# Emitting what falls due at a projection product behind its first four matmuls

## The diff under test

The tick of a product, which emits all tokens that have fallen due, is moved from behind the product's second half to behind its first half, ahead of the `pump` in the middle. The product's own eviction is still deferred to the tick of the next product. The list's order changes in the same way for evictions, stores, convolutions and the scaling of w_o.

```diff
@@ -113,10 +113,10 @@
         p = len(self.prods)
         self.prods.append((kind, c, n, j, i, b))
         self.tl.append(("mm", p, 0))
+        self.tick()
         if kind not in ("gcE", "uE"):
             self.pump()
         self.tl.append(("mm", p, 1))
-        self.tick()
         self.defer(1, "ev", p)
```

## The program it belongs to

```python
def _layer(x, w_in, conv_w, g_attn, g_conv, w_o, ...):
    p = x @ w_in                        # [q | k | v | u | gate_b | gate_c], 512 columns each
    attn = _mixed_dilated_attention(q, k, v)     # 8 heads of 64; (window, dilation) = (128,1), (512,4), (2048,16)
    conv = gate_b * conv3(gate_c * u)            # depthwise, width 3
    mix = concat(rms(attn) * g_attn, rms(conv) * g_conv) @ w_o
    x = LN1(ALPHA * x + mix)
    return LN2(ALPHA * x + (silu(x @ w_gate) * (x @ w_up)) @ w_down)     # D_FF 2816
```

## Where the time went without the edit

| what | value |
|---|---|
| time, median of 3 runs | 3257.12 us (3248.49 to 3329.53) |
| the profiled execution's own time, its span | 3257.78 us, 3256.1 us |
| TensorE matmul busy | 3094.9 us (95%) |
| VectorE, ScalarE, GpSimd busy | 1583.7, 946.9, 1192.4 us |
| TensorE busy from 250 to 500, 500 to 750, 750 to 1000 us | 231.04, 238.81, 219.13 us |
| granted clock in the same three stretches | 1.00, 1.00, 0.96 |
| TensorE busy from 1300 to 2000 us | 700.00 us |

### Its profile

How to read it: one execution, slowest core, us unless ns; L and a number is a source line. 1 busy time by engine, 2 the same in 40 slices (tenths; PEclk the granted TensorE clock), 3 DMA queues, 4 the chain that set the end, 5 groups by cost and what they waited for, 6 DMA issues and landing times.

```text
span 3256.1 us, 53901 instructions; the slowest of 8 cores (3230.7 to 3256.1 us)
## 1 busy us (share of the span) xinstructions
PE 3094.9 (95%) x18688; PEld 1502.7 (46%) x18688; DVE 1583.7 (49%) x2459; ACT 946.9 (29%) x1248; POOL 1192.4 (37%) x857
## 2 busy tenths in 40 slices
PE   7899999999889859999999999999999999999998
PEld 3345554555444434444444444444444444444443
DVE  2137667766788743443444343434433434444333
ACT  1137766766665621111111111111111111111210
POOL 0003433323466532443433424424434344244230
PEclk9999999999999979999999999999999999999999
DMA  9998867786896555435435444353354354443532
GB/s 185 201 217 181 186 161 176 165 187 166 179 205 167 155 133 162 143 94 183 141 109 170 136 127 159 108 175 133 104 175 145 111 167 128 140 152 98 177 114 72
DMA packets 366262, 495.33 MB, mean 152 GB/s; under 512 B 174256, under 2 KB 290992, under 8 KB 363568
## 3 DMA queue, kind: packets, MB, share of 16 engines
q1 hardware_dynamic: 228224, 355.81, 35.6%
q0 software_dynamic: 55168, 83.38, 14.2%
q10 hardware_dynamic: 82608, 52.71, 6.9%
HBM read 437.29 MB, written 99.61 MB: 165 GB/s over the span
## 4 chain that ended last, share of the span: by engine, by line
PE 86%; DMA 5%; DVE 5%; issue 3%; ACT 1%; SPq 1%; POOL 0%; DVEq 0%; ACTq 0%; POOLq 0%
PE ps L884 37%; PE ps L896 19%; PE ps L927 13%; PE ps L857 7%; PE ps L985 5%; PE ps L955 3%; PE ps L924 3%; DMA qs<-a_st 1%; DVE a_PT L1356 1%; DMA a_win<-w_in 1%; DVE a_yst L1315 1%; DMA ys<-a_yst 1%; ACT a_PT L1092 1%; DVE a_At L1376 1%; SPq L1591 1%
## 5 line engine op out<-in xcount | busy, mean ns | idle before, releaser
L927 PE MATMUL ps<-a_xT,a_win 128*128 128x512 bf16 x2624 | 617.6, 384 | 99.0 <-DVE a_gsave L1325 36.5
L884 PE MATMUL ps<-c_x1T,a_win 128*128 128x512 bf16 (+1 forms) x2816 | 623.2, 378 | 0.0
L884 PE MATMUL ps<-c_x1T,c_wr 128*128 128x512 bf16 (+1 forms) x2784 | 613.8, 377 | 0.0
L1217 DVE TENSOR_TENSOR c_hTlo<-ps,c_sg 128x512 bf16<-128x512 f32 x320 | 221.0, 692 | 747.5 <-PE ps L884 724.3
L1027 ACT ACTIVATE c_sg<-ps 128x512 f32<-128x512 f32 x352 | 210.0, 597 | 1261.4 <-PE ps L884 1261.0
L1092 ACT ACTIVATE a_PT<-ps 128x1024 bf16<-128x1024 f32 x384 | 388.2, 1024 | 263.9 <-PE ps L955 253.9
L927 PEld LDWEIGHTS ps<-a_xT,a_win 128*128 128x128 bf16 x2624 | 249.3, 99 | 393.2 <-issue 147.4
L884 PEld LDWEIGHTS ps<-c_x1T,a_win 128*128 128x128 bf16 x2816 | 274.3, 98 | 328.8 <-issue 3.6
L884 PEld LDWEIGHTS ps<-c_x1T,c_wr 128*128 128x128 bf16 x2784 | 270.5, 98 | 323.1
L1356 DVE TENSOR_TENSOR a_PT<-a_PT,a_et 128x1024 bf16<-128x1024 bf16 x384 | 317.9, 834 | 169.4 <-ACT a_PT L1092 166.6
L1436 POOL TENSOR_TENSOR c_sc<-c_sc,mhalf 128x1 f32<-128x1 f32 x128 | 78.9, 617 | 829.1 <-DVE c_sc L1134 828.4
(11 more groups left out here) (131 smaller groups left out, 2913.2 us busy)
## 6 DMA issues: line engine op xcount, KB each, us to landing
a_win<-wgu SPq DMA_DIRECT2D x176, 512.0 KB, 3.4
c_wr<-wgu SPq DMA_DIRECT2D x174, 512.0 KB, 3.4
a_Vt<-vs SPq DMA_DIRECT2D x256, 192.0 KB, 4.7
yo<-c_ob POOLq DMA_DIRECT2D x63, 512.0 KB, 4.0
a_xT<-xt POOLq DMA_DIRECT2D x25, 1024.0 KB, 16.7
a_Kp<-ks ACTq DMA_DIRECT2D x16, 1024.0 KB, 11.9
a_Vt<-vs SPq DMA_DIRECT2D x64, 240.0 KB, 7.0
vs<-a_vst SPq DMA_DIRECT2D x72, 192.0 KB, 6.5
```

The costliest lines, as they stand in the source:

```text
L884: mm = e.matmul(pp[u][:, g, cols], lhsT=wr[wr_slot(gi)][:, g, k, :], rhs=x1T[:, k, cols], start=k == 0, stop=k == 7, skip_group_check=True)
L927: mm = e.matmul(bank(b)[:, 0:6 if i < 0 else 512], lhsT=win[:, cb, k, j * 128:(j + 1) * 128], rhs=rhs, start=k == 0, stop=k == 7, skip_gro ...
L1217: e.tensor_tensor(out=hT(f), in0=pp[u][:, 1, :], in1=sg[f % 2][:], op=ALU.mult).then_inc(s_hT, 1)
```

## Expected

TensorE was taken to set the pace, with some 70 us of bank waits in the mixed stretch; 12 us stay and about 0.6 of the other 58 returns, so 3257 - 35 = 3222 us, range 3195 to 3250.

## Timing with the edit

Change in run time: -0.4%.

The changed kernel takes 3242.55 us (median; the kernel before, in the same comparison, 3257.13 us). The ratio is 0.996, with a 95% interval from 0.9944 to 0.9976: faster by 0.4%, some 14 us, where 35 us were forecast. The profiled execution took 3242.55 us, the span of its slowest core is 3240.9 us. That is core 2; the page before was of core 5.

The account below looks back on a forecast made before the run.

Parts of the forecast that it names:

- The delayed multiplies and exponentials are mostly harmless: Mixed stretch: VectorE already idles 145.0 us for exponentials and TensorE waits for them only 5.9 us, so delaying them costs little.
- The picture of the order behind it: Mixed stretch: TensorE's order stays almost as it was; each eviction moves ahead of the attention step inside the next product.
- What comes back at the banks: TensorE's waits for product evictions, some 70 us: 12 us stay, about 0.6 of the remaining 58 us returns, 35 us.
- 12 us of waits that stay: Bank waits behind the w_o load, its scaling now nearer that load, or a slow convolution store: 12 us not returning.
- The way to the other side: Mixed stretch: ScalarE's evictions, 0.6 us each at roughly 146 products, delay scores: +88 us, 3310 us; over 2% slower 0.03.
- The second phase was untouched: Feed-forward part after the mixed stretch: the change leaves it untouched, so no term for it enters the sum.

## Looking back

### Why the prediction was right in direction and wrong in size

**The failed step: "The delayed multiplies and exponentials are mostly harmless".** The prediction asked what else TensorE waits for and named only the exponentials, 5.9 us. It put at nothing the third thing that VectorE does in an attention step, the accumulation (L1366, 1.22 us), for which TensorE waited a mere 0.7 us before. In the changed kernel the value products wait 18.9 us for the accumulation, which frees their one pair of banks, up to 6.05 us at a time. This is the main cause of the missing gain: waits at the product banks fell by 37.6 us, 18.2 us came back at the accumulations and 3.1 us at the exponentials, and the sum of all waits fell by about 16 us, where the time fell by 14 us (ratio 0.996, 0.9944 to 0.9976).

**The picture of the order behind it was wrong too.** The prediction said that TensorE's order stays almost as it was and that each eviction moves ahead of an attention step. The evictions do come half a product earlier, but so does attention, whose start hangs on the same `tick`: 378 of 384 score tokens moved as far. VectorE's list kept its order but for 11 of 788 tokens. It is TensorE that now does an attention step ahead of a half product that stood ahead of it, and so comes to the value products sooner. The 0.7 us of the kernel before were a product of the old order: TensorE stopped at the product bank first, and VectorE got the accumulation done meanwhile.

**What comes back at the banks was sized nearly right, in part by luck.** The prediction put the waits for product banks at some 70 us and the part that returns at 35 us. They fell from 67.8 to 30.2 us, by 37.6 us. But some of them did not end, they only moved: at the start of the gate_b products the wait was 3.90 us at the bank before and 6.05 us at the accumulation after. With VectorE's evictions alone put behind the second half again, and attention left early, the bank waits on VectorE were 61.8 us, the accumulation waits 3.0 us and the time 3257.18 us, no different from the kernel before (ratio 1.0002). So both the gain and the loss hang on how soon these evictions come. No run moved attention by itself.

**How much of the loss another order avoids.** With the accumulation of the middle attention step put ahead of the evictions, where it stood in neither kernel, the accumulation waits fell from 18.9 to 8.8 us, and the bank waits rose only from 30.2 to 34.7 us; the time was 3233.34 us, 0.9929 of the kernel before (0.9902 to 0.9956, which overlaps the changed kernel's interval). All waits fell from 90 to 82 us, so some 8 of the 21 us given back were avoidable by this order. The rest fits a VectorE that is behind at these places: at the start of the gate_b products it was 0.72 us at the accumulation and 3.03 us at the bank with the accumulation first. None of the orders tried removed it, and no run shortened VectorE's work.

**The scaling of w_o added waits of its own.** The prediction saw that it would stand half a product nearer its load, but counted it, with a slow store, only among 12 us of waits that stay, and let it add none. The scaling waited 4.8 us for its load on the slowest core before (2.0 to 5.6 us on the eight) and 9.0 us on the slowest core after (2.2 to 9.0 us), and the longest bank wait was over 4 us on four of eight cores. With the eight scalings alone put back, it was 2.4 us on all cores, bank waits on VectorE were 24.6 us instead of 30.0, and the time was 3236.06 us (ratio 0.9938, 0.9913 to 0.9963). With the accumulation first as well it was 3228.8 us, against 3242.11 us for the change on the same chip; the accumulation's share of that difference shows in the waits (8.2 against 18.8 us), that of w_o is not clearly apart.

**The way to the other side did not come.** It had ScalarE's evictions step ahead of the exponentials at some 146 products, for 88 us. The trace before has 128 such evictions from 195 us on, and ScalarE's list kept its order but for one token of 748. TensorE's score waits rose from 5.9 to 9.0 us. With ScalarE's evictions alone put back they fell to 5.3 us, but bank waits of 11.3 us on ScalarE came instead; the ratio was 0.9971 (0.9952 to 0.999), not clearly apart from the changed kernel's.

**The second phase was untouched, as said**: from the last value product to the last matmul of the down products it took 2090.2 us before and 2089.7 us after.

### What to carry to other kernels

When one wait of the leading engine goes away, ask of every other resource that the same helper engine frees whether it was on time by itself or only because the leading engine had already stopped; a wait of 0.7 us in the profile says nothing of the slack behind it. Where one line moves many things, write out each engine's own order before and after: here the engine whose work was meant to move kept its order, and the leading engine's changed. When many follow-ups are moved ahead of other work with one line, move each kind by what waits for it and what it waits for: an eviction and an accumulation each free a bank, while a scaling that waits for a DMA holds up what stands behind it, here for up to 9.0 us.

### What the runs showed of the hardware

VectorE's operations with two inputs in SBUF were much slower while GpSimd worked at the convolution, in both kernels, and those with one input in PSUM were not. The normalisation (L1376, two operations merged in a row) of the changed kernel, first with GpSimd idle, then with it at work:

```profile
719.71 1.38 DVE L1376 TENSOR_TENSOR a_At<-a_acc,a_rec 64x512 bf16<-64x512 f32 x2
...
756.23 2.56 DVE L1376 TENSOR_TENSOR a_At<-a_acc,a_rec 64x512 bf16<-64x512 f32 x2
...
758.83 1.65 DVE L1356 TENSOR_TENSOR a_PT<-a_PT,a_et 128x1024 bf16<-128x1024 bf16 x1
...
762.09 1.05 DVE L1309 TENSOR_TENSOR a_lastc<-a_lastc 128x4 f32<-128x4 f32 x1
```

```profile
757.32 0.94 POOL L1493 TENSOR_SCALAR a_t<-a_hb,cwt 128x512 f32<-128x512 f32 x1 [0.17 <-POOL a_ct L1491]
758.41 1.52 POOL L1495 TENSOR_TENSOR a_ct<-a_ct,a_t 128x512 f32<-128x512 f32 x1
```

On the slowest core of the changed kernel, from 250 us on, the multiply (L1356) took 1.07 us on average where it ran beside the convolution (161 times) and 0.69 us elsewhere (203 times). An operation on four elements a partition (L1309) took 1.05 us here and 0.16 us in the kernel before, where another of the kind (L1307) took 1.05 us instead. The accumulation, which reads PSUM and SBUF, kept to 1.207 to 1.225 us in all 64 cases. This makes VectorE slower just where the convolution's products need it; how much of the waits it causes was not measured. The Trainium skill, SBUF — State Buffer, "SBUF: two separate sides", says that VectorE and GpSimd share one pair of ports under a lock held for a whole instruction, and that a VectorE operation with two SBUF inputs needs it against a GpSimd operation that reads SBUF. The traces agree (1.07 against 0.69 us), though no run here took GpSimd's work away.

Of the order on one engine, the trace near 760 us shows that the accumulation waited behind a chain of evictions: its input, the value products that start at 756.81 us, was done at 757.88 us, and it started at 765.69 us. The Trainium skill, PSUM — Partial Sum Buffer, "Engine vs sequencer instructions", calls the queues of ScalarE and VectorE strict FIFO, which agrees with it.
